# Moving eight low-part subtractions from GpSimd into VectorE's softmax loop, and reordering some weight copies

**Profile.** One profiled execution on the slowest core, in us unless ns is written; L12 is line 12 of the kernel. 1 busy time (PEld: TensorE's weight loads), 2 busy tenths in 40 slices (PEclk: granted clock), 3 DMA queues, 4 the chain that ended last, 5 costly groups with the idle time before them and its releaser, 6 DMA issues.

```text
span 1202.3 us, 15688 instructions; the slowest of 8 cores (1198.8 to 1202.3 us)
## 1 busy us (share of the span) xinstructions
PE 1173.7 (98%) x6462; PEld 1021.4 (85%) x6462; DVE 630.0 (52%) x851; ACT 391.3 (33%) x613; POOL 108.7 (9%) x91
## 2 busy tenths in 40 slices
PE   6999999999999999999999999999979999999997
PEld 4788888888888888888888888988868999999997
DVE  5786767666676654533325563266278432221063
ACT  5853333334333332212213410343055432000123
POOL 0000000000000000000003340040141331000100
PEclk9999999999999999999999999999999999999999
DMA  8523131322313185422312231345034675788872
GB/s 269 168 103 106 53 105 55 103 84 75 105 53 121 55 229 196 149 88 94 104 40 67 83 110 40 119 156 128 1 105 143 233 259 170 265 272 253 276 237 76
DMA packets 48671, 160.73 MB, mean 134 GB/s; under 512 B 5704, under 2 KB 6600, under 8 KB 48472
## 3 DMA queue, kind: packets, MB, share of 16 engines
q1 hardware_dynamic: 45520, 153.02, 40.1%
q10 hardware_dynamic: 3080, 6.72, 2.1%
HBM read 144.06 MB, written 12.06 MB: 130 GB/s over the span
## 4 chain that ended last, share of the span: by engine, by line
PE 91%; DMA 3%; ACT 2%; DVE 2%; SPq 1%; issue 0%; POOL 0%; DVEq 0%; ACTq 0%; POOLq 0%
PE ps L565 20%; PE ps L567 20%; PE ps L566 20%; PE ps L651 18%; PE ps L660 2%; PE ps L662 2%; PE ps L661 2%; DMA opf<-in_x 1%; PE ps L901 1%; DMA x_token<-in_x_token 1%; PE ps L850 1%; PE ps L784 1%; PE ps L668 1%; PE ps L669 1%; PE ps L670 1%; DMA raw<-in_w_dk 1%
## 5 line engine op out<-in xcount | busy, mean ns | idle before, releaser
L565 PE MATMUL ps<-op,wa 128*128 128x512 f32 x624 | 244.6, 392 | 12.3 <-DVE wa L1483 11.7
L567 PE MATMUL ps<-op,wa 128*128 128x512 f32 x624 | 243.7, 391 | 0.0
L566 PE MATMUL ps<-op,wa 128*128 128x512 f32 x624 | 243.7, 391 | 0.0
L565 PEld LDWEIGHTS ps<-op,wa 128*128 128x128 f32 x624 | 117.8, 189 | 37.3 <-DVE wa L1483 11.7
L566 PEld LDWEIGHTS ps<-op,wa 128*128 128x128 f32 x624 | 117.9, 189 | 24.7 <-issue 0.2
L567 PEld LDWEIGHTS ps<-op,wa 128*128 128x128 f32 x624 | 117.7, 189 | 24.7
L1056 ACT ACTIVATE w_hi<-raw 128x768 fp32r<-128x768 f32 (+2 forms) x55 | 48.8, 897 | 144.7 <-PE ps L567 107.7
L1678 DVE SCALAR_TENSOR_TENSOR xt<-ps,xt 128x1024 f32<-128x1024 f32 x32 | 39.1, 1223 | 92.9 <-PE ps L567 92.9
L1094 ACT ACTIVATE kept<-ps 128x512 f32<-128x512 f32 x80 | 47.8, 597 | 102.5 <-PE ps L567 102.5
L565 PE MATMUL ps<-hd,w_hi 128*128 128x512 f32 x192 | 74.7, 389 | 0.0
L566 PE MATMUL ps<-hd,w_hi 128*128 128x512 f32 x192 | 74.7, 389 | 0.0
(11 more groups left out here) (300 smaller groups left out, 2180.8 us busy)
## 6 DMA issues: line engine op xcount, KB each, us to landing
hidden_spill<-T SPq DMA_DIRECT2D x22, 512.0 KB, 6.9
raw_up<-in_w_gate SPq DMA_DIRECT2D x21, 512.0 KB, 5.1
raw_up<-in_w_up SPq DMA_DIRECT2D x21, 512.0 KB, 6.2
raw<-in_w_down SPq DMA_DIRECT2D x26, 384.0 KB, 3.4
T<-hidden_spill SPq DMA_DIRECT2D x18, 512.0 KB, 4.3
raw_more<-in_w_up SPq DMA_DIRECT2D x10, 512.0 KB, 5.5
raw_late<-in_w_gate SPq DMA_DIRECT2D x9, 512.0 KB, 4.3
raw_late<-in_w_up SPq DMA_DIRECT2D x9, 512.0 KB, 4.5
```

The costliest lines, as they stand in the source:

```text
L565: pe.matmul(dst, w[0], x_hi, start=first, stop=False, skip_group_check=True)
L566: pe.matmul(dst, w[0], x_lo, start=False, stop=False, skip_group_check=True)
L567: return pe.matmul(dst, w[1], x_hi, start=False, stop=last, skip_group_check=True)
```

**Old kernel.**

| what | us |
|---|---|
| time, median of 3 runs | 1229.82 (1207.5 to 1343.73) |
| the profiled execution, its span | 1204.04, 1202.3 |
| TensorE busy over the span | 1173.7 (98%) |
| VectorE, ScalarE, GpSimd busy | 630.0 (52%), 391.3 (33%), 108.7 (9%) |
| the chain that ended last: TensorE, transfers | 91%, 3% of the span |
| TensorE's waits from 905 us to the end, the three that are listed | 0.5, 0.3 and under |
| `difference`'s scaling (L1835) in the steps after the first | 0.74 each |
| 910 to 920 us: TensorE busy, VectorE busy | 10.00, 8.05 of 10 |

**Reference program.**

```python
dv = h @ w_dv                                   # 1024 tokens, 512 columns
s = einsum('bqhcd,bkhcd->bhcqk', dq, dk) / sqrt(dh);  p = softmax(where(mask, s, -inf))
a = p[:, :, 0] - lam * p[:, :, 1]               # differential attention, 4 heads
y_diff = einsum('bhqk,bkhe->bqhe', a, dv)
m = rmsnorm(mem, mem_norm)                      # 256 memory rows
kv = m @ wkv;  k = kv[..., :D_MODEL]            # memory keys: 8 column blocks of 128
```

**Modification.** The eight `kx` low parts move from GpSimd's program to VectorE's: `kx` 0 and 1 between the last evacuations of the `dv` product, `kx` 2 after the memory rows' low parts, `kx` 3 to 7 in steps 1 to 5 of the softmax loop, behind `difference`. On ScalarE the high part of `kx` 2 now comes behind the memory rows' high parts. In the loop over the `dk` groups, the copy of the next weight unit now comes ahead of the copies of the keys themselves, on both engines. GpSimd keeps the `vx` low parts.

```diff
-        by_pool = place[U["kx"]]
+        by_pool = place[U["vx"]]
# ScalarE
             for j in range(H):
                 act.wait_ge(sem["group_read"], N["dk"] + j + 1)
+                hi(U["dk"] + j + 1 if j < H - 1 else U["dv"])
                 for c in range(2):
                     act.activation(dk[own_rows(c), j, c], T1[own_rows(c)], ACT.Copy).then_inc(sem["diff_keys_hi"], 1)
-                hi(U["dk"] + j + 1 if j < H - 1 else U["dv"])
...
-            for j in range(1, 2 * 2):
+            for j in range(1, 3):
                 hi(U["dv"] + j)
...
             for k in range(KT):
                 act.activation(mx[:, k, 0], mraw[:, k], ACT.Copy, scale=gain[:, G_MEM + k:G_MEM + k + 1]).then_inc(sem["memory_hi"], 1)
+            hi(U["dv"] + 3)
# VectorE
+                lo(U["dk"] + j + 1 if j < H - 1 else U["dv"])
                 dve.wait_ge(sem["diff_keys_hi"], 2 * (j + 1))
...
                     dve.tensor_tensor(dk_lo[rows, j % 2], T1[rows], dk[rows, j, c].bitcast(F32), ALU.subtract).then_inc(sem["diff_keys_lo"], 1)
-                lo(U["dk"] + j + 1 if j < H - 1 else U["dv"])
...
-            token_values("dv", dv, DV_GROUPS, range(2, len(DV_GROUPS)))
+            token_values("dv", dv, DV_GROUPS, range(2, len(DV_GROUPS) - 2))
+            for j in (1, 2):
+                lo(U["dv"] + j)
+            token_values("dv", dv, DV_GROUPS, range(len(DV_GROUPS) - 2, len(DV_GROUPS)))
...
                                          in1=mx[:, k, 0].bitcast(F32), op0=ALU.mult, op1=ALU.subtract).then_inc(sem["memory_lo"], 1)
+            lo(U["dv"] + 3)
             dve.wait_ge(sem["masks_in"], 32)
             for i in range(2 * H):
...
                     difference(i - 1)
+                if 1 <= i <= KT - W + 1:
+                    lo(U["kx"] + i - 1)
                 for j in memory_units(i):
                     memory_keys(j)
# GpSimd
-            for i in range(by_pool, by_pool + KT):
-                lo(i)
...
-            for i in range(by_pool + KT, len(split)):
+            for i in range(by_pool, len(split)):
                 lo(i)
```

**Effect.** New time over old: 0.992, so faster.

| what | before | after |
|---|---|---|
| median of 5 runs, us | 1229.82 (1207.5 to 1370.52) | 1197.0 (1196.19 to 1243.93) |
| profiled execution, its span, us | 1204.04, 1202.3 | 1197.0, 1195.2 |
| TensorE busy, us | 1173.7 | 1174.4 |
| GpSimd busy, us | 108.7 | 89.3 |

The ratio of after to before is 0.992, with a 95% interval of 0.9897 to 0.9944: 0.8% faster, some 9.7 us of 1208.

What follows compares the result with a forecast made beforehand. TensorE was taken to set the end almost everywhere, gaining only its few waits around the softmax loop. 4.4 + 1.7 + 2 + 1.2 - 1.5 = about 8 us (0.65%) gave 1198 us, range 1190 to 1215.

Steps and rivals of the forecast that it cites:

- the base: Starting time of the forecast: the profiled 1204.04 us and the lowest run of 1207.5, since the repeats of before spread widely.
- The wait for the first difference: TensorE's wait at the softmax loop's first difference: with no GpSimd work there, 4.4 us was to go.
- the clock behind it: Granted clock of 0.83 over 10 us behind the first difference's wait: about 1.7 us more was to go.
- The memory rows: TensorE's 2.2 us wait for their low part: to fall by about 2, by ScalarE's order and the missing GpSimd copy.
- The last value weights: TensorE's wait for their low part: the weights-first order in the key loop was to take the 1.2 us.
- VectorE's own copies: Eight copies of 1.23 us, five in softmax steps 1 to 5, making VectorE level with TensorE or just slower: 1 to 2 us charged.
- The rival: Five copies put VectorE on the path in full (6 us), short waits lower the clock (2 us): about 1205 us; no separate chance.
- The upper bound of 1215: Upper end of the forecast range for the kernel's time, 1190 to 1215 us around 1198.

**Why the prediction was right on the mechanism and the time, and wrong on its base.**

The forecast was a gain of about 8 us and 1198 us, counted from the profiled 1204.04 and the lowest run of 1207.5. The measured time is 1197.0 us, the ratio 0.992 (0.9897 to 0.9944), and the stage itself is 9.07 us shorter on the slowest core. The step that failed is the base: the prediction put its time on those two figures, while the time given for the kernel before is the median of 1229.82 us, and against that 1198 us claims 2.6%, three times the measured 0.8%. The sum carried only 0.65%; it should have been stated as that ratio, since the repeats of before spread from 1207.5 to 1370.52 and their median says little of the kernel. That the time came within 1 us is in part luck: the stage gained 1 us more than was summed, but the slowest core after reached it 2.09 us later than the slowest core before.

The main cause: GpSimd's subtractions held up VectorE while TensorE waited for VectorE's first difference. In the kernel before, a 72 x 1 product of VectorE took 2.40 us where it takes 0.15 alone, and a scaling 2.90 where it takes 0.74; the first ended with a GpSimd subtraction, the second 0.5 us behind the next, and TensorE waited 4.4 us. With the low parts back on GpSimd under the new orders, the wait was 4.0 us. With three subtractions added on GpSimd that nobody reads, the changed kernel got a wait of 2.3 us and 3.3 us of time. With the work left on GpSimd but begun only behind each difference, the wait was gone and the time within 0.05% of the changed kernel (1311.88 against 1311.20). From the value product to the eighth transposition the low parts on GpSimd take 102.78 us, held back 98.39, and on VectorE 96.92; of the last 1.5, 0.8 lies in a stretch where the clock of the held kernel's slowest core was lower. So most of the gain there is that nothing runs on GpSimd beside a difference, and at most the rest is VectorE's quicker subtraction.

The Trainium skill, SBUF — State Buffer, section Who interferes with whom, says that VectorE and GpSimd share a pair of ports which one instruction holds to its end, and that VectorE needs it with two inputs in SBUF or in a 2-port mode. The trace agrees: the product and the scaling waited to the end of a subtraction, while the mask, with its scores in PSUM, took 1.22 us beside one, and the reciprocal, with one input, its usual 0.15. In which mode the scaling ran, no run shows.

Point by point, on the slowest core:

- The wait for the first difference (4.4 us) and the clock behind it (1.7 forecast). From the first memory-key product to the first transposition the stage went from 16.23 to 11.56 us, 4.67 less. From the first to the eighth transposition before took 39.82; cores that had waited only 0.9 took 38.28, so the clock that fell behind the long wait cost 1.54.
- The memory rows (2 us forecast). From the first score product to the first memory-key product: 4.18 before, 1.87 after, 2.31 less. The forecast gave it to ScalarE's order and the missing GpSimd copy together, but each is nearly enough alone: with only the low parts moved to VectorE, and the old orders, it was 2.38, and with only the new orders 1.87, as the GpSimd copy then came behind the memory rows.
- The last value weights (1.2 forecast): 45.75 before, 44.35 after, 1.40 less, by the weights going ahead of the keys' copies: with the low parts moved and the old orders it was 45.75.
- VectorE's own copies, charged with 1 to 2 us: this term was too high. The loop takes 39.13 us after, against 38.28 on the cores before that hardly waited, so they cost 0.85, of which 0.5 is one wait for the second difference. VectorE is busy 9.9 of 10 there, and still TensorE waits for it only twice, 0.8 us in all, of which 0.3 was there before.

The sum is 4.67 + 2.31 + 1.40 + (39.82 - 39.13) = 9.07 us, where 8 were forecast.

The rival, that the copies put VectorE on the path in full and bring waits and a lower clock, did not come about: the granted clock was 1.00 from 870 to 920 us.

What the forecast did not see is that the profiled core was a bad case. Five of the eight cores waited 0.9 us for the first difference and gained only 5.3 us. On them the clock had fallen earlier, behind the wait for the memory rows, so that TensorE came 1.3 us later to the first transposition, and the third subtraction began only behind the product and the scaling, so that the difference was done 2.2 us sooner. The kernel's time is that of the slowest core, and after the change all cores take 96.9 us for this stretch, where they had taken 102.2 to 107.2. The upper bound of 1215 was wider than needed.

**What to carry to other kernels.**

When a VectorE instruction takes several times its usual time, look at what GpSimd runs in that moment: if it ends together with a GpSimd instruction, suspect a collision, by which work off the critical path on GpSimd lengthens what is on it. Adding such work whose results nobody reads, and holding it back, puts this to the test. Moving the work is one cure; holding it back until VectorE turns to operands in PSUM was worth nearly as much here (1311.88 against 1311.20 us), at no cost to VectorE. And compare all cores before sizing such a wait: a collision is a matter of timing, and here the profiled core was one of three with a wait of 4.4 us, where five had 0.9.

**What the runs showed of the hardware that was not expected.**

- Who is held varies with the instant. GpSimd's three subtractions in a row let VectorE in between them: in the kernel before the product waited through the second and the scaling through the third; with the low parts back on GpSimd under the new orders the product waited (2.18 us), the scaling followed it at once (0.74) and the last instruction took 3.24, where it takes 1.28. GpSimd pays as well: its three took 7.09 us in the first case, 7.66 in the second and 8.30 as the added work that nobody reads. On core 2 of the kernel before, a subtraction begun in the middle of the difference's last instruction took 3.11 us and not 2.4.
- VectorE at 9.9 of 10 busy did not set the pace for long: from the first to the eighth transposition the loop lost 0.85 us, all of it in the first two steps (6.00 and 6.34 us against 5.29 and 6.20 on the cores before that hardly waited); the other five took as long as before.
- With GpSimd's subtractions held behind each difference, the granted clock of the slowest core was 0.87 and 0.85 over the two windows from 950 to 970 us, though TensorE waited only 0.3 us there; the changed kernel showed 1.00 at that place, and so did four of the eight cores of the same run at this stage. Why is left open; it goes with 14.24 us instead of 13.42 from the first score product to the first transposition.
